# Attention weights turned on two halves of the array's rows, and a pair of units read out by one engine

**Profile.** How to read it: one execution, slowest core, us unless ns; L and a number is a source line. 1 busy time by engine, 2 the same in 40 slices (tenths; PEclk the granted TensorE clock), 3 DMA queues, 4 the chain that set the end, 5 groups by cost and what they waited for, 6 DMA issues and landing times. The chain is left out here.

```text
span 2629.0 us, 44804 instructions
## 1 busy us (share of the span) xinstructions
PE 2508.5 (95%) x14473; PEld 2045.6 (78%) x14475; DVE 1500.7 (57%) x1971; ACT 1294.4 (49%) x2307; POOL 588.7 (22%) x646
## 2 busy tenths in 40 slices
PE   9999999999999999999999999799999999999992
PEld 7888888666666678887888888678877788888882
DVE  5221343698888874443433333666988755556654
ACT  5221211698998951133322222346877745555653
POOL 0000011477777720000000000012222211111112
PEclk9999999999999999999999999899999999999996
DMA  7433231304201023333223222348999866676858
GB/s 264 158 131 128 84 132 62 101 24 159 69 23 46 2 106 116 112 153 107 89 93 107 100 99 97 136 165 297 384 383 363 304 201 198 220 268 209 291 180 302
DMA packets 146480, 424.69 MB, mean 162 GB/s; under 512 B 22603, under 2 KB 31307, under 8 KB 145329
## 3 DMA queue, kind: packets, MB, share of 16 engines
q1 hardware_dynamic: 131952, 387.93, 40.1%
q0 software_dynamic: 14400, 35.05, 5.5%
HBM read 339.65 MB, written 100.66 MB: 167 GB/s over the span
## 5 line engine op out<-in xcount | busy, mean ns | idle before, releaser
L685 POOL TENSOR_TENSOR stick_weight<-stick_weight,stick_left 128x512 f32<-128x512 f32 (+3 forms) x320 | 328.3, 1040 | 126.1 <-DVE stick_left L817 121.6
L1888 DVE TENSOR_TENSOR moe_w_lo<-moe_w_lo_raw,moe_w_hi (+1 forms) x256 | 298.9, 1219 | 62.9 <-ACT moe_w_hi L1884 35.8
L1884 ACT CAST moe_w_hi<-moe_w_lo_raw (+1 forms) x256 | 256.4, 1052 | 49.2 <-DMA moe_w_lo_raw<-in_w 38.7
L817 DVE TENSOR_TENSOR_SCAN stick_left<-stick_z_ps,stick_left,stick_any_row 128x512 f32<-128x512 f32 x192 | 240.1, 1274 | 35.4 <-ACT stick_z_ps L780 35.0
L778 ACT ACTIVATE stick_weight<-stick_z_ps 128x512 f32<-128x512 f32 (+3 forms) x320 | 173.6, 543 | 32.5 <-PE stick_z_ps L727 21.0
L740 PE MATMUL stick_t_ps<-all_ident,stick_weight 128*128 128x128 f32 x1088 | 165.3, 281 | 18.9 <-DVE stick_weight_t L825 9.2
L780 ACT ACTIVATE stick_z_ps<-stick_z_ps 128x512 f32<-128x512 f32 (+3 forms) x320 | 165.7, 518 | 10.2
L740 PEld LDWEIGHTS stick_t_ps<-all_ident,stick_weight 128*128 128x128 f32 x1088 | 115.9, 141 | 69.9 <-issue 45.4
L75 PE MATMUL exp_g_ps<-moe_w_hi,exp_x_hi 128*128 x376 | 151.2, 402 | 10.8 <-DVE exp_x_lo L2418 10.5
L75 PE MATMUL proj_z_ps<-proj_w_hi,proj_h_hi 128*128 128x512 f32 x384 | 151.9, 396 | 2.5 <-DVE proj_h_lo L403 2.5
L2442 DVE TENSOR_TENSOR moe_w_lo<-moe_w_lo_raw,moe_w_hi 128x1024 f32 (+1 forms) x128 | 148.0, 1218 | 8.6 <-ACT moe_w_hi L2398 8.2
(11 more groups left out here) (318 smaller groups left out, 5811.0 us busy)
## 6 DMA issues: line engine op xcount, KB each, us to landing
moe_w_lo_raw<-in_w SPq DMA_DIRECT2D x384, 512.0 KB
proj_w_lo_raw<-in_w_in SPq DMA_DIRECT2D x40, 256.0 KB, 6.2
proj_xs<-in_x SPq DMA_DIRECT2D x16, 512.0 KB, 4.5
qt_scratch<-proj_qk_out SPq DMA_DIRECT2D x16, 512.0 KB, 2.8
kt_scratch<-proj_qk_out SPq DMA_DIRECT2D x16, 512.0 KB, 2.8
mix_q<-qt_scratch SPq DMA_DIRECT2D x16, 512.0 KB
mix_out_xs<-in_x SPq DMA_DIRECT2D x16, 512.0 KB, 4.5
x_scratch<-mix_out_xs SPq DMA_DIRECT2D x16, 512.0 KB, 3.0
```

What stands on the lines that cost most here:

```text
L685: nc.gpsimd.tensor_tensor(taken, taken, after, ALU.mult).then_inc(weight_done, 1)
L817: nc.vector.tensor_tensor_scan(row[:, c * BANK:c * BANK + keys][:, ::-1], back, any_row[:, 0:keys], start, ALU.mult, ALU.bypass).then_inc( ...
L1884: nc.scalar.copy(self.w13_hi[:, self.w13_at(e, i)], self.w13_raw[:, self.w13_at(e, i)]).then_inc(self.w13_cut, 1)
L1888: ops.tensor_tensor(self.w13_lo[:, self.w13_at(e, i)], self.w13_raw[:, self.w13_at(e, i)], as_f32(self.w13_hi[:, self.w13_at(e, i)]), ALU. ...
```

**Timings so far.**

- time, median of 3: 2630.97 us (2629.95 to 2631.86)
- span of the profiled execution: 2629.0 us
- busy in the whole span: PE 2508.5, DVE 1500.7, ACT 1294.4, POOL 588.7 us
- busy in 713 to 827 us, inside the attention: PE 109.12, ACT 102.57, DVE 99.57, POOL 82.61 of 114 us; granted clock 1.00
- the same, 827 to 941 us: PE 108.54, ACT 101.68, DVE 98.52, POOL 82.38 of 114 us

**Task.**

```python
z = jnp.einsum('bhqd,bhkd->bhqk', qi, kh).astype(jnp.float32) * scale
q_pos = i * QBLK + jnp.arange(QBLK)
strict = key_pos[None, :] < q_pos[:, None]
log_1mb = jnp.where(strict, jax.nn.log_sigmoid(-z), 0.0)
after = lax.cumsum(log_1mb, axis=3, reverse=True) - log_1mb
a = jnp.where(strict, jnp.exp(jax.nn.log_sigmoid(z) + after), 0.0)
return jnp.einsum('bhqk,bhkd->bhqd', a.astype(vh.dtype), vh)
```

**Change tried.** The identity and the mask for the diagonal's product are laid out so that each 64 rows serve one half of the queries, and the mask is added by four products of 64 rows instead of two of 128. A unit's weights are turned by 64 queries at a time, on the rows of the array on which they lie, each half into its own half of the PSUM tile. A pair is turned as one step with one count, after both copies of the pair before, and both units of a pair are copied by the same engine.

```diff
-                for tile, compare, fill in ((ident, ALU.not_equal, 1.0), (ident_bf, ALU.not_equal, 1.0), (above, ALU.is_gt, -1e30)):
-                    nc.gpsimd.affine_select(out=tile, in_=tile, compare_op=compare, fill=fill, base=0,
-                                            pattern=[[-1, P]], channel_multiplier=1).then_inc(masked, 1)
+                nc.gpsimd.affine_select(out=ident, in_=ident, compare_op=ALU.not_equal, fill=1.0, base=0,
+                                        pattern=[[-1, P]], channel_multiplier=1).then_inc(masked, 1)
+                for n, (tile, compare, fill) in enumerate(((rows_of, ALU.not_equal, 1.0), (above, ALU.is_gt, -1e30))):
+                    for side in range(2):
+                        pool.wait_ge(masked, 2 * n + side + 1)
+                        part = tile[side * P // 2:(side + 1) * P // 2]
+                        nc.gpsimd.affine_select(out=part, in_=part, compare_op=compare, fill=fill, base=0,
+                                                pattern=[[P // 2, 2], [-1, P]], channel_multiplier=1).then_inc(masked, 1)
...
-    by_dve = [n % 5 in (1, 3) for n in range(n_units)]
+    by_dve = [n // 2 % 5 in (1, 3) for n in range(n_units)]
...
+    HALF = P // 2
+    halves = [slice(0, HALF), slice(HALF, P)]
...
-        t_ps = s.psum("t_ps", [P, 2, per, P])
+        t_ps = s.psum("t_ps", [P, 2, 2, per, HALF])
...
+        def turned(n, blocks):
+            return t_ps[:, :, n % 2, 0:blocks].rearrange("p h b q -> p b h q")
+
+        def kept(n, blocks):
+            return weight_t[:, n % T_SLOTS, 0:blocks].rearrange("p b (h q) -> p b h q", h=2)
...
                     if head_of_tile:
-                        for side in range(2):
-                            last = nc.tensor.matmul(z_ps[:, (n + side) % SLOTS, keys - P:keys], ident_bf, above, start=False, stop=True)
+                        for half in range(2):
+                            for side in range(2):
+                                last = nc.tensor.matmul(z_ps[:, (n + side) % SLOTS, keys - P:keys], rows_of[loads.rows(side), half],
+                                                        above[loads.rows(side), half], start=False, stop=half == 1)
                     last.then_inc(z_done, 1)
 
-                def turn(n):
-                    pe.wait_ge(weight_done, n + 1)
+                def turn_pair(n):
                     if n >= 2:
                         wait_copy(pe, n - 2)
-                    for b in range(units[n][4] // P):
-                        last = nc.tensor.transpose(t_ps[:, n % 2, b], weight[:, n % W_SLOTS, b * P:(b + 1) * P], ident)
+                        wait_copy(pe, n - 1)
+                    for unit in (n, n + 1):
+                        pe.wait_ge(weight_done, unit + 1)
+                        for b in range(units[n][4] // P):
+                            for half, cut in enumerate(halves):
+                                last = nc.tensor.transpose(t_ps[:, half, unit % 2, b], weight[cut, unit % W_SLOTS, b * P:(b + 1) * P], ident[cut, cut])
                     last.then_inc(t_done, 1)
...
-                        turn(n - T_AT)
-                        turn(n - T_AT + 1)
+                        turn_pair(n - T_AT)
...
-                        act.wait_ge(t_done, n - W_SLOTS + 1)
+                        act.wait_ge(t_done, (n - W_SLOTS) // 2 + 1)
...
-                    act.wait_ge(t_done, n + 1)
+                    act.wait_ge(t_done, n // 2 + 1)
...
-                    nc.scalar.copy(weight_t[:, n % T_SLOTS, 0:blocks], t_ps[:, n % 2, 0:blocks]).then_inc(copied_act, 1)
+                    nc.scalar.copy(kept(n, blocks), turned(n, blocks)).then_inc(copied_act, 1)
...
-                    dve.wait_ge(t_done, n + 1)
+                    dve.wait_ge(t_done, n // 2 + 1)
...
-                    nc.vector.tensor_copy(weight_t[:, n % T_SLOTS, 0:blocks], t_ps[:, n % 2, 0:blocks]).then_inc(copied_dve, 1)
+                    nc.vector.tensor_copy(kept(n, blocks), turned(n, blocks)).then_inc(copied_dve, 1)
```

More of the change, by code:

```diff
@@ L88, in wait_past, with project @@
         engine.wait_ge(sem, count)
-def project(nc, x, gain, w_in, v_gain, w_spatial, b_spatial, out_gain, ident, half, ident_bf, above, first_heads, qt, kt, v, ya, parked):
+def project(nc, x, gain, w_in, v_gain, w_spatial, b_spatial, out_gain, ident, half, rows_of, above, first_heads, qt, kt, v, ya, parked):
     tokens, width = x.shape
@@ L285, in _ @@
                 nc.gpsimd.memset(half[:], -0.5).then_inc(filled, 1)
-                nc.gpsimd.memset(ident_bf, 0.0).then_inc(filled, 1)
+                nc.gpsimd.memset(rows_of, 0.0).then_inc(filled, 1)
                 nc.gpsimd.memset(above, 0.0).then_inc(filled, 1)
                 pool.wait_ge(filled, 4)
-                for tile, compare, fill in ((ident, ALU.not_equal, 1.0), (ident_bf, ALU.not_equal, 1.0), (above, ALU.is_gt, -1e30)):
-                    nc.gpsimd.affine_select(out=tile, in_=tile, compare_op=compare, fill=fill, base=0,
-                                            pattern=[[-1, P]], channel_multiplier=1).then_inc(masked, 1)
+                nc.gpsimd.affine_select(out=ident, in_=ident, compare_op=ALU.not_equal, fill=1.0, base=0,
[6 more added lines that the diff above has]
+                                                pattern=[[P // 2, 2], [-1, P]], channel_multiplier=1).then_inc(masked, 1)
+                pool.wait_ge(masked, 5)
                 for t in range(tiles):
@@ L542, in mix @@
                     last.then_inc(mixed, 1)
-                pe.wait_ge(masked, 3)
+                pe.wait_ge(masked, 1)
                 keep_busy(nc.tensor, mix_ps[:, 0], ident, 22)
@@ L623, in load_first, with attend_stick @@
         self.load_v(sp, v, 0, 0)
-def attend_stick(nc, qt, kt, v, loads, out_loads, ident, ident_bf, above, yb_t):
+def attend_stick(nc, qt, kt, v, loads, out_loads, ident, rows_of, above, yb_t):
     pairs, head_dim, tokens = qt.shape[0], qt.shape[2] // 2, qt.shape[3]
@@ L2558, in build_trunk @@
                 m = Scope(nc, mixing, "mix")
-                ident_bf, above = m.sbuf("ident_bf", [P, P], BF16), m.sbuf("above", [P, P], BF16)
+                rows_of, above = m.sbuf("rows_of", [P, 2, P], BF16), m.sbuf("above", [P, 2, P], BF16)
                 first_heads = StickLoads(m, heads, head_dim, tokens)
                 project(nc, x[0], norm_mix[0], w_in[0], v_norm[0], w_spatial[0], b_spatial[0], out_norm_a[0], ident[:], half,
-                        ident_bf[:], above[:], first_heads, qt, kt, v, ya, parked)
+                        rows_of[:], above[:], first_heads, qt, kt, v, ya, parked)
                 yb_t = m.sbuf("yb_t", [P, half_width // P, tokens])
@@ L2565, in build_trunk @@
                 memory.rows_at = out_loads.xs_at
-                attend_stick(nc, qt, kt, v, first_heads, out_loads, ident[:], ident_bf[:], above[:], yb_t)
+                attend_stick(nc, qt, kt, v, first_heads, out_loads, ident[:], rows_of[:], above[:], yb_t)
                 project_out(nc, out_loads, yb_t, memory, ident[:], half, x1)
```

**After the run.** The edit cost 1.2% of the run time.

The kernel after takes 2661.27 us (2660.0 to 2664.72) against 2630.46 us: ratio 1.0116, 95% interval 1.0104 to 1.0129. It is about 31 us slower, outside the forecast range. Nearly all of it lies in the attention: its last turning starts at 973.8 us of the trace instead of 941.2, 32.6 us later, and the whole profiled execution is 33.9 us longer (2662.9 against 2629.0 us).

The account below looks back on a forecast made before the run. The prediction held TensorE, ScalarE and VectorE nearly equal in attention (3.00, 3.09, 3.08 us a pair). Waits of 21 us plus about 10 us elsewhere, against 22 us given back, made a gain of about 10 us: 2621 us, range 2592 to 2655.

Parts of the forecast that it names:

- Where TensorE stands: Attention, full pair of 512 keys: TensorE takes 3.00 us without a real gap, beside ScalarE's 3.09 and VectorE's 3.08.
- take the load from TensorE: Attention: with the change TensorE falls to about 2.5 us a pair and bounds nothing.
- What the halves save on TensorE: Attention, turning a pair: halves of the array side by side take an estimated 0.5 to 0.6 us instead of 1.02.
- the step that failed: Attention, copy loop: ScalarE's copy about 0.5 us late after VectorE's pairs, two in five, giving back about 22 us.
- the 21 us of ScalarE's waits for scores: Attention, full pairs: ScalarE's 21.0 us of waits ahead of its first sigmoid were set as gain against the loop's cost.
- The gain of about 10 us that the prediction gave to short pairs and to the mask: Attention, short pairs and heads: about 10 us of gain; the mask no longer makes the array change its division.
- The side named as the strongest risk: Attention: 64-row loads don't overlap, and the copy loop costs 0.85 us, not 0.5: about 2650 us; slower had chance 0.36.

**Why the prediction was wrong.**

**The main cause: turning a pair only after both copies of the pair before, made one behind the other on one engine.** With the weights turned whole, on all 128 rows, both copies by one engine and the pair turned as one step (the coupling), the kernel took 2690.84 us; with only the joint wait taken out, so that each unit's turning waits for the copy two units back, 2654.05 us: 36.8 us for that wait. One engine for both copies, alone, costs 17.6 us (2648.42 against 2630.86), and one count for the pair, by which no copy starts before both units are turned, 5.6 us more. Turning and masking on halves of the rows gives 29.6 us back (2690.84 to 2661.27). 17.6 + 5.6 + 36.8 - 29.6 = 30.4 us. These steps lead from the kernel before to the kernel after, so that they add up proves nothing by itself; the loss of 30.8 us measured directly (2661.27 against 2630.46) differs by the spread between two sets of runs of the kernel before. What one step is worth depends on what is already in: against the 17.6 us of one engine alone stand 20.4 us for the pair as one step alone, and 60.0 us for both. While the two units of a pair are on two engines, their copies can overlap; with one engine, its other work for a unit stands between them. How the 17.6 us of one engine alone come about was not taken apart further.

**Where TensorE stands.** The prediction counted 3.00 us of TensorE for a pair of 512 keys, beside 3.09 of ScalarE and 3.08 of VectorE, so three engines close to each other. From turning to turning it was 2.94 us in the stretch it read (803.88 to 806.82), since the next scores start while the last values still run. Over the attention TensorE was busy 435.11 of 455.60 us before, and ScalarE 410.54. That the change would take the load from TensorE held: 393.36 of 488.60 us after.

**What the halves save on TensorE.** The prediction estimated 0.5 to 0.6 us for the sixteen turnings of a pair on halves; from their start to that of the values they took 0.64 us (841.24 to 841.88) instead of 1.02. This was right but for a little. Over the 112 full pairs 0.38 us each would be 42.6 us; between the kernels with the full coupling the halves brought 29.6, so not all of the saving reached the end.

**What the coupling costs: the step that failed.** The prediction said that the loop through the copies makes ScalarE late by 0.5 us, and only after a pair that VectorE reads out, 22 us in all, and that against it the 21 us of ScalarE's waits for scores vanish. Both terms failed. With whole turnings the coupling cost 60.0 us, and with the halves in, TensorE still idles ahead of turnings behind ScalarE's copies too, 54.1 us, and 37.6 us behind VectorE's, 91.7 us instead of 18.3. In the stretch looked at, turning to turning took 3.31 us over a pair that VectorE copies and 3.22 us over one that ScalarE copies: the prediction had 0.5 + 0.67 + 1.27 + 0.67 = 3.11 us for the first and no cost for the second. Each turning started 0.10 us after the second copy had ended, the turnings took 0.71 us from first start to last end, and ScalarE has its copies of the output in the loop besides.

The two terms are also not separate. TensorE's instructions run in the order scores, turning, values, so a turning that waits holds back the values and the next pair's scores behind it, and ScalarE gets those scores late; and what ScalarE is to copy is late itself. ScalarE's waits for scores in full pairs rose from 21.0 to 36.8 us; one engine for both copies, alone, had already raised them to 37.7. All that ScalarE waited for TensorE (scores, scores with the mask, turnings) grows from kernel to kernel about as the time does, while its work stays the same (waits from the profiled execution of each kernel, times from the medians):

| kernel | ScalarE waits for TensorE, us | more than before | time, more than before |
|---|---|---|---|
| before | 32.1 | | |
| one engine for both copies, nothing else | 52.7 | 20.6 | 17.6 |
| the pair as one step, nothing else | 47.9 | 15.8 | 20.4 |
| one engine, one count, no joint wait | 53.9 | 21.8 | 23.2 |
| both, whole turnings | 91.2 | 59.1 | 60.0 |
| both, halves: the kernel after | 66.0 | 33.9 | 30.8 |
| the kernel after, the two copies back to back | 42.3 | 10.2 | 9.4 |

**The gain of about 10 us that the prediction gave to short pairs and to the mask.** The mask on halves alone left the time at 2630.6 us against 2630.83, so that part brought nothing that can be measured. What the halved turnings would bring in short pairs without the coupling was not tried.

**The side named as the strongest risk.** The prediction named about 2650 us for the case that the 64-row weight loads don't overlap and that the loop costs 0.85 us instead of 0.5. The first did not come: sixteen loads of 64 rows spanned 0.60 us, eight of 128 rows 0.86 us. The second did, and by more: 0.85 us in two of five full pairs would be 38 us, and the coupling cost 60.0.

**The place of the copies.** That it matters was seen directly: with the change in and the two copies of a pair back to back, the kernel took 2640.24 us, 21.0 us less, and TensorE's idle time ahead of turnings for copies fell from 91.7 to 8.4 us. It did not come below the kernel before, since VectorE then makes two copies ahead of a scan, and TensorE waited 57.2 us for scans ahead of scores.

**Why the change carries the coupling with it.** The two halves of a unit are in two banks of PSUM, and each bank holds a half of both units; before, each unit had a bank. With a single pair of banks, the next pair is written where both copies of this one read. The Trainium skill, TensorEngine Tiling (Array Packing), Restrictions and Gotchas, says that different row tiles write to different PSUM banks, and its PSUM — Partial Sum Buffer, PSUM bank collisions raise a hardware error, that two engines may not access one bank on the same partitions at once, two readers included. No run here shows such a collision; halves with copies by two engines were not run. The Trainium skill, TensorEngine Tiling (Array Packing), Performance Considerations, also says that tiling speeds up TensorE but not the reading of PSUM. The trace agrees: 0.64 us instead of 1.02 for turning a pair, and 591 and 677 ns for a copy where 592 and 668 ns stood.

**The clock.** The granted clock over the attention fell from 0.99 to 0.96. Between its two levels, 2.4 and 1.2 GHz, 0.96 means about 0.04 / 0.5 = 8% of the stage at the lower one, some 39 us against 9 before (0.01 / 0.5 of its stage), both estimates from rounded clocks. The lower stretch looked at closely follows idle time: TensorE was busy 1.23 and 0.94 of 2 us at 868 and 870 us, and at 872 the clock was 0.50; sixteen value products there took 1.91 us instead of 1.09. By this estimate, thirty more microseconds at half speed can cost at most 15 us of TensorE's time, and how much of that is on the way to the end stays open. It isn't the main cause: the kernel with whole turnings and the full coupling lost 60.0 us at a clock of 0.99.

**What to carry to other kernels.**

When two units come to share a buffer that was one for each, count the loop anew: its length is all that stands in program order between the release of the buffer and its next release, on every engine it crosses, and if an in-order engine waits in that loop, whatever is queued behind the wait joins it. Where the engines are all nearly full, as TensorE, ScalarE and VectorE were here (435, 411 and 396 of 456 us), cutting the work of the fullest is worth little if it takes away the slack of one buffer; here 0.38 us less a pair on TensorE brought 29.6 us while the coupling that it needed took 60.0. If the coupling is necessary, make the releasing operations one behind the other, which gave back 21.0 us here, and look at what they then delay. Before an engine's waits are counted as a gain, ask whether the change puts new waits in their place.

**What was not expected of the hardware.**

Sixteen turnings of 64 queries by 128 keys each, with an identity of 64 columns, took 0.71 us from first start to last end, with 223 ns for one, so one started every (0.71 - 0.22) / 15 = 33 ns; a 128x128 block is then turned every 66 ns, where eight whole blocks started every (1.09 - 0.27) / 7 = 117 ns. The weight loads, 128 columns wide in both, did not get shorter singly (143 ns mean for 64 rows, 141 ns for 128), but sixteen fit into 0.60 us, where eight took 0.86 us: one began every (0.60 - 0.14) / 15 = 31 ns instead of every (0.86 - 0.14) / 7 = 103 ns, so they overlap in both kernels, and more of them at once on the halves. The timeline rows of the loads, after and before:

```profile
841.21 0.60 PEld L762 LDWEIGHTS stick_t_ps<-all_ident,stick_weight 64*128 64x128 f32 x16 [1.01 <-ACT stick_weight_t L808]
```

```profile
803.88 0.86 PEld L740 LDWEIGHTS stick_t_ps<-all_ident,stick_weight 128*128 128x128 f32 x8 [0.36 <-POOL stick_weight L685]
```

The Trainium skill, TensorE: Matmul & The Clock Gate, LDWEIGHTS, says that the time of a load goes by its columns and not by its rows. For a single load the trace agrees (143 and 141 ns).

The clock fell to its lower level although the engine was not idle for long, as the windows of the kernel after around one such fall show (us, busy us and count of PE, PEld, DVE, ACT, POOL, granted clock, DMA share, GB/s):

```profile
868.00:870.00 2.00, 1.23 (x16) 0.72 (x14) 1.28 (x1) 1.94 (x6) 0.86 (x2) 1.00 0.03 8
870.00:872.00 2.00, 0.94 (x14) 0.91 (x16) 1.51 (x2) 1.97 (x5) 1.35 (x2) 0.89 0.00 0
872.00:874.00 2.00, 2.00 (x18) 1.57 (x16) 2.00 (x4) 0.73 (x2) 2.00 (x2) 0.50 0.00 0
874.00:876.00 2.00, 2.00 (x30) 1.48 (x26) 0.13 (x1) 0.98 (x2) 0.87 (x2) 0.76 0.00 0
```

Its longest wait for a copy there was 1.83 us, ahead of the turning at 871.06 us, and the clock of 0.89 in the window from 870 to 872 us, between levels of 1 and 0.5, says that it fell within that window.
